# Two stage boundaries of a diffusion block: where four weight loads are issued, and a merge stage and a ConvFFN stage in one block

## The diff under test

The loads of WAF, WAX, GA and GX are issued by GpSimd as the first instructions of the normalisation stage and no longer at the end of its modulation stream. Merge and ConvFFN become one block: each engine runs its merge stream and then its ConvFFN stream. The load of the taps FCQ and the clearing of U move into GpSimd's merge stream, after the store of tile 28 and a wait for the last merge matmul. What the barrier had ordered is now ordered by waits: `merge_left` (transposes, evictions, residuals and stores of the merge are done) stands ahead of the first use of memory and of the PSUM banks that the merge's tail still holds, while the first up-projection waits only for the gate products and for 34 evictions.

```diff
@@ pool_mod
-        e.dma_start(out=WAF[:], in_=win_v[:, :, 0:512]).then_inc(*inc("waf", 16))
-        e.dma_start(out=WAX[:], in_=win_v[:, :, 512:1536]).then_inc(*inc("wax", 16))
-        e.dma_start(out=GA[:], in_=ga_d).then_inc(*inc("gates", 16))
-        e.dma_start(out=GX[:], in_=gx_d).then_inc(*inc("gates", 16))
@@ pool_a
         e = q.e
+        e.dma_start(out=WAF[:], in_=win_v[:, :, 0:512]).then_inc(*inc("waf", 16))
+        e.dma_start(out=WAX[:], in_=win_v[:, :, 512:1536]).then_inc(*inc("wax", 16))
+        e.dma_start(out=GA[:], in_=ga_d).then_inc(*inc("gates", 16))
+        e.dma_start(out=GX[:], in_=gx_d).then_inc(*inc("gates", 16))
         e.memset(ZXC[:], 0.0).then_inc(*inc("zxc0"))
@@ pool_b
+            if n == 28:
+                q.wait_ge("b_mm", 2 * NSTEP)
+                e.dma_start(out=FCQ[:], in_=fcq_d).then_inc(*inc("taps", 16))
+                e.memset(U[:], 0.0).then_inc(*inc("u_pad"))
         later_rows(7)
+
+    def merge_left(q):
+
+        q.wait_ge("b_tr", 64)
+        q.wait_ge("b_ev", 64)
+        q.wait_ge("b_x1", 64)
+        q.wait_ge("b_xs", 32)
         for i in range(6):
             q.wait_ge(f"x1st{i}", 64 * len(range(i, 32, 6)))
         for i in range(2):
             q.wait_ge(f"hst{i}", 128)
         q.wait_ge("hal", 16)
-
-    stage(pe_b, act_b, dve_b, pool_b, sp_b)
-    over("rows_in wo_in yb1 rb0 rb1 gg0 ... b_tr b_ev")
@@ sp_g: turn_u
             q.wait_ge("v_mm", 8 * (s - 1))
+            if s == 0:
+                merge_left(q)
@@ pe_g: up
+                if s == 0:
+                    q.wait_ge("b_gt", 2 * 2 * 32)
+                    q.wait_ge("b_ev", 2 * 17)
@@ pe_g: conv
+            if s == 0:
+                q.wait_ge("b_og", 64)
+                q.wait_ge("b_ev", 64)
...
@@ pool_g
-        e.dma_start(out=FCQ[:], in_=fcq_d).then_inc(*inc("taps", 16))
-        e.memset(U[:], 0.0).then_inc(*inc("u_pad"))
         q.wait_ge("taps", 16)
+        q.wait_ge("b_og", 64)
@@
+    def then(first, second):
+        def both(q):
+            first(q)
+            second(q)
+        return both
+
+    stage(then(pe_b, pe_g), then(act_b, act_g), then(dve_b, dve_g), then(pool_b, pool_g), then(sp_b, sp_g))
```

More of the change, by code:

```diff
@@ L1375, in pool_b @@
         q.wait_ge("hal", 16)
-    stage(pe_b, act_b, dve_b, pool_b, sp_b)
-    over("rows_in wo_in yb1 rb0 rb1 gg0 gg1 gg2 gg3 xq0 xq1 xq2 xq3 xq4 xq5 "
-         "b_mm b_gt b_mg b_omm b_og b_x1 b_sum b_rms b_rcp b_xs b_tr b_ev")
     PL = 17 * 33
@@ L1765, in pool_g @@
             q.wait_ge(f"os{i}", 64 * len([t for t in range(32) if t % 5 == i]))
-    stage(pe_g, act_g, dve_g, pool_g, sp_g)
+    def then(first, second):
[4 more added lines that the diff above has]
+    stage(then(pe_b, pe_g), then(act_b, act_g), then(dve_b, dve_g), then(pool_b, pool_g), then(sp_b, sp_g))
     return nc
```

## The computation

```python
h_ctx = modulate(ctx, norm1_g, csh1, csc1)
zc_x = h_ctx @ w_in[:, 512:1536]
hcf, hcb = lru_scans(zc_x, *lru_p, zero_state)
h_lat = modulate(x, norm1_g, sh1, sc1)             # needs the modulation vectors
z_f, z_x, z_y, z_g = split_in(h_lat @ w_in)        # 512 | 1024 | 1024 | 2048
hf, hb = lru_scans(z_x, *lru_p, h0_lat)            # gate weights lru_ga_w, lru_gx_w
f = fourier_mix(z_f) @ w_f
r = ((hf + hb) * gelu(z_y)) @ w_r
x = x + g1 * ((sigmoid(g_f) * f + sigmoid(g_r) * r) @ w_o)          # merge
h2 = modulate(x, norm2_g, sh2, sc2)
u = dwconv2d(h2 @ w_up, conv_w, conv_b)            # 3x3 over the 64x64 grid, 5632 channels
gate, val = split(u)
x = x + g2 * ((gelu(gate) * val) @ w_down)         # ConvFFN
out = rms_norm(x, final_g)
```

## Baseline

| | before |
|---|---|
| time, median of 3 runs | 2728.71 us |
| the three runs | 2728.71, 2977.21, 2686.9 us |
| the profiled execution's own time | 2670.64 us |
| its span (slowest core, core 1) | 2669.1 us |
| spans of the 8 cores | 2650.6 to 2669.1 us |
| TensorE busy | 2316.7 us (87%) |
| VectorE, ScalarE, GpSimd busy | 1326.5, 1164.4, 967.5 us |
| mean granted TensorE clock of core 1 | 0.961 |

### Profiler output for the unedited kernel

The page is one execution under the profiler, slowest core; times in us unless marked ns, Lnnn a source line. Parts: engine busy times, 40 slices in busy tenths (PEclk is TensorE's granted clock), DMA queues, the critical chain, the costliest instruction groups (busy, mean ns, idle before and its releaser), DMA issues. The chain is left out here.

```text
span 2669.1 us, 37294 instructions; the slowest of 8 cores (2650.6 to 2669.1 us)
## 1 busy us (share of the span) xinstructions
PE 2316.7 (87%) x11736; PEld 1083.0 (41%) x11736; DVE 1326.5 (50%) x1785; ACT 1164.4 (44%) x1951; POOL 967.5 (36%) x1241
## 2 busy tenths in 40 slices
PE   0685589989899947999979999998998999999896
PEld 0442334434344423555434444443443444444342
DVE  0675658878888774777712222222432222222233
ACT  0764878878888871445522222221112222222111
POOL 0000022211222100222337777665215777776322
PEclk9897899999999978999979999999999999999998
DMA  9435299999765359888723443436873434433784
GB/s 176 138 127 175 80 161 153 165 144 155 129 122 110 91 103 291 261 268 279 220 69 96 109 110 93 108 95 191 275 236 103 113 100 105 110 92 92 223 279 130
DMA packets 285902, 405.62 MB, mean 152 GB/s; under 512 B 72048, under 2 KB 197872, under 8 KB 285456
## 3 DMA queue, kind: packets, MB, share of 16 engines
q1 hardware_dynamic: 188800, 277.28, 35.5%
q0 software_dynamic: 96912, 125.97, 24.4%
HBM read 285.23 MB, written 114.96 MB: 150 GB/s over the span
## 5 line engine op out<-in xcount | busy, mean ns | idle before, releaser
L1544 PE MATMUL ps<-H,rgn 128*128 128x512 bf16 (+1 forms) x3520 | 643.4, 344 | 29.0 <-DVE U L1649 15.7
L1544 PEld LDWEIGHTS ps<-H,rgn 128*128 128x128 bf16 x3520 | 302.2, 98 | 379.5 <-issue 43.8
L1709 POOL TENSOR_TENSOR DG<-I,FCQ 128x2048 bf16<-128x2048 bf16 x88 | 318.6, 3622 | 302.8 <-PE ps L1561 297.5
L1649 DVE CAST U<-ps 128x512 bf16<-128x512 f32 (+1 forms) x220 | 127.7, 598 | 508.8 <-PE ps L1544 350.3
L1719 POOL DMA_DIRECT2D PB<-P x704 | 345.8, 499 | 13.7 <-DVE P L1690 8.0
L1608 ACT ACTIVATE U<-ps 128x512 bf16<-128x512 f32 (+1 forms) x220 | 110.6, 525 | 545.7 <-PE ps L1544 354.1
L1561 PE MATMUL ps<-UT,DG 128*128 128x512 bf16 x1408 | 324.8, 388 | 12.0 <-DMA UT<-U 11.7
L1690 DVE SCALAR_TENSOR_TENSOR P<-ps,FBQ,GTG 128x512 bf16<-128x512 f32 x176 | 132.1, 751 | 220.0 <-PE ps L1561 209.2
L1561 PEld LDWEIGHTS ps<-UT,DG 128*128 128x128 bf16 x1408 | 134.3, 98 | 182.3 <-issue 19.3
L1636 ACT ACTIVATE GTG<-ps,FBQ 128x512 f32<-128x512 f32 x176 | 120.8, 687 | 190.8 <-DVE P L1690 135.1
L1355 POOL DMA_DIRECT2D x_s<-XQ x128 | 66.9, 539 | 332.7 <-DVE XQ L1338 331.1
(11 more groups left out here) (176 smaller groups left out, 3395.1 us busy)
## 6 DMA issues: line engine op xcount, KB each, us to landing
UT<-U SPq DMA_DIRECT2D x704, 70.1 KB, 2.1
gate_s<-GR SPq DMA_DIRECT2D x128, 256.0 KB, 6.1
GG<-gate_s SPq DMA_DIRECT2D x64, 512.0 KB, 5.1
rgn<-wu_s SPq DMA_DIRECT2D x44, 512.0 KB, 5.0
PB<-P POOLq DMA_DIRECT2D x704, 32.0 KB, 2.0
rgn<-wd_s SPq DMA_DIRECT2D x40, 512.0 KB, 5.9
wdh<-wd_s SPq DMA_DIRECT2D x40, 512.0 KB, 5.8
XA<-x SPq DMA_DIRECT2D x8, 2048.0 KB, 10.0
```

Source lines behind the costliest of these rows:

```text
L1544: ins = e.matmul(o, lhsT=w[:, kc, (c % 2) * 128:(c % 2) * 128 + 128], rhs=rhs, start=kc == 0, stop=kc == 7)
L1649: return e.tensor_copy(out=dst, in_=src)
L1709: e.tensor_tensor(out=DG[d % 3][:], in0=I32[:].unsqueeze(1).broadcast_to([128, 64, 32]), in1=FCQ[:, 2 * (s % 22) + wi, :].unsqueeze(2).bro ...
```

## Measured

New time over old: 0.9915, so faster.

| | before | after |
|---|---|---|
| median of 9 runs | 2696.22 us | 2675.64 us |
| lowest | 2682.25 us | 2659.36 us |
| ratio after / before | | 0.9915, 95% interval 0.9888 to 0.9942 |
| profiled execution's own time | 2670.64 us | 2662.98 us |
| its span, mean granted clock of its slowest core | 2669.1 us, 0.961 | 2661.4 us, 0.958 |

The ratio is 23 us of 2690 (16 to 30 by its interval). The two profiled executions alone differ by only 8 us; the profiled one of before was shorter than every one of the 9 timed ones.

The account below looks back on a forecast made before the run. The prediction took TensorE to bound the kernel except where it idles at two boundaries. Its terms, 29 - 4 + 11 = 36 us off (1.3%), gave 2650 us from 2687, with a range of 2617 to 2700.

Parts of the forecast that it names:

- the 29 us of idle time in front of the normalisation: Between modulation and normalisation: GpSimd's block stays open until its casting loads land; moving four loads starts normalisation 29 us earlier.
- I take off 4 us for late x blocks and late WAX: In the normalisation: the moved loads compete with the x tiles, costing 4 us of the 29 us gain.
- the loads need 30 to 40 us from their issue: In the normalisation: WAF, WAX, GA and GX, 4 MB written, need 30 us or more, up to 40 beside x.
- WAF and WAX would be in just as they were wanted: In the normalisation: WAF lands before the transposes ahead of its first product are done, WAX at about 79 us, when wanted.
- 11 us at the merge's barrier: Between merge and ConvFFN: the first up-projection follows the merge's last transpose at once, saving 11 of 11.5 us at the barrier.
- the clearing of U ... done before: At the merge's end: the clearing of U and the diagonal weights are done before they are wanted; no cost was counted.

## Afterwards

### Why the direction was right and the size too large

**The main cause of the gain: a block stays open until the casting loads that its GpSimd issued have landed.** The prediction took the 29 us of idle time in front of the normalisation for that. It holds. In the kernel before, the last of those loads landed at 70.7 us and the next stage started at 71.25; with the four loads behind the barrier it starts 0.3 us after the modulation's last arithmetic, at 44.3 us; with only the two gate loads left in the modulation stage, which nothing there reads, it started at 50.5 us, as they landed (49.1 and 49.6 us on one core). In every kernel with such loads left in the modulation stage the next stage began 0.5 us after the last of them had landed, on all 8 cores. SyncE's load of the first block of x doesn't hold the block open: in the changed kernel it landed 0.8 to 1.9 us after the next stage had begun. Whether it is the cast or only GpSimd's queue that makes the difference, no run separates. With the move of the loads alone the kernel measured 0.991 of the time before (0.9862 to 0.9959).

**The term that failed: "I take off 4 us for late x blocks and late WAX".** It was to be taken from the 29 us by which the normalisation would start earlier, and it measured 11: the start moved by 26.9 us, the stage's last WAF product by 16.0. The prediction had reckoned that the loads need 30 to 40 us from their issue (GX landed 40.1 to 45.2 us after it, depending on the core), and that WAF and WAX would be in just as they were wanted. Late x blocks were in the term by name, but their landing was not worked out: the second block of x, which had landed in 8 to 11 us with the casting loads gone, took 20 beside them, and the third 21 to 24; ScalarE waited 7.1 to 11.8 us for the two, depending on the core, 0 before. Late WAX cost nothing: it had landed 7 us or more before its first product. The page "DMA: Bandwidth & Descriptors" of the Trainium skill, section "Queues, rings and completion order", says that each DMA engine goes round-robin between the queues that have work. The trace agrees as far as it goes: x, from SyncE's queue, and the casting loads, from GpSimd's, both went on at once, x landed late, and the casting loads took 40 us and more.

It was the casting loads that held up x, and holding them back only moved the wait: with the three later loads held until the second block of x had landed, the first WAF product came 8.9 us earlier still, and TensorE then waited 5.9 to 11.4 us for WAX; the last WAF product came at 203.0 us instead of 201.4. That points to DMA time as such and not to the order as the limit, though only one other order was run. Before the change that DMA time had been spent under the idle gap; about 27 us of idle became 16 us of gain and 11 us of a later wait.

**The term that was half right: 11 us at the merge's barrier.** The distance from the merge's last transpose to the first up-projection fell from 11.9 to 0.2 us on the 8 cores' median, as forecast. But "the clearing of U ... done before" it is wanted was taken as free, because GpSimd had the time. It was not free for VectorE: the fill of 3.88 us, moved into the merge's tail, stretched one scaling from 0.75 to 3.64 us on all 8 cores, TensorE stood idle for 4 us before the transposes that wait for it, and its clock fell to the lower of its two levels (granted 0.50, 1.2 GHz), so that the next group of 16 products took 4.1 to 5.6 us where it takes 3.6 elsewhere. The merge's tail, from its last gate product to its last transpose, grew from 30.7 to 35.4 us, which leaves 11.7 - 4.7 = 7 us. With eight small fills of the padding in place of the large one the scaling took 0.75 us and the tail 30.5 to 30.7 us. The page "SBUF — State Buffer" of the Trainium skill, section "Who interferes with whom", states the rule: a VectorE operation in one of its two-port modes and a GpSimd instruction exclude each other for a whole instruction. The trace agrees, though it doesn't show the mode: the scaling began 0.78 us into the fill and ended 0.54 us after it.

**The sum.** 16 at the head and 7 at the merge are 23 us; the ratio 0.9915 of 2690 us is 22.9. That the two meet so closely is luck, as the interval of the ratio spans 16 to 30 us. The forecast was 29 - 4 + 11 = 36. Of the 13 us between, 7 lie in the term for late loads, 4 at the merge, and 2 in the 29, which was read on one core and measured 26.9 over the eight. The moved loads alone measured a ratio of 0.991 and the single block alone 0.9983 (0.9943 to 1.0022), the latter not distinguishable from nothing by its time; both intervals hold the shares from the traces (0.9941 and 0.9974). So the 7 us of the merge rest on the traces alone.

**What the profiled executions hide.** They differ by 8 us and not by 23. Up to the first up-projection the changed kernel's cores are 16.7 us ahead (medians), at the end 14.1; the other 6 us are the spread of the cores, since the time is that of the slowest one, and it lay 13 us above the median here and 6.5 before. The two parts alone would have put the first up-projection 23 us ahead. The rest was lost between the last WAF product and the end of the LRU's projections: 751.8 us before, 758.3 in the changed kernel (differences of the medians). In the kernel with the single block alone, where nothing ahead of the LRU was changed, that stretch took 757.8, and with the loads alone moved 752.5. So these 6 us are variation between executions and not a cost of the change. Why one execution's stretch is 6 us longer than another's was not looked into.

### What to carry to other kernels

Where all engines stand idle at the end of a stage, compare the time at which the last load that GpSimd issued there landed with the start of the next stage, also if no instruction waits for that load; then ask whose DMA time the idle gap was, since the bytes still have to move and will be wanted beside the next stage's input. Work moved to an engine with time to spare is not free: look which instructions of its neighbour it will lie beside, and whether those are on the path. And check a size read from one execution per kernel against milestones of all cores, stage by stage.

### What the hardware showed that I had not expected

- A fill of 3.88 us on GpSimd (128 x 4488, bf16) held an f32 scaling of 128 x 1024 on VectorE for 2.9 us, but the merge's tail became 4.7 us longer in the changed kernel and 5.9 with the single block alone: TensorE's granted clock fell to 0.50 (1.2 GHz) behind 4 us of idle time, and on some cores (2 of 8, and 7 of 8) a second scaling was stretched too, to 1.4 us.
- The casting loads of WAX, GA and GX, 3 MB as written, were issued beside the loads of x and behind WAF, and the last of them landed 40 to 45 us after its issue; the DMA engines of core 4 were busy for 0.95 to 0.99 of the time from 43 to 92 us at 181 to 237 GB/s.
- A stage's end waited for GpSimd's casting loads, but not for SyncE's plain load of x, which landed up to 1.9 us after the next stage had begun.
